# Two transformer blocks on one core: stacked query parts in differential attention, and a new order around the compression

## The chip, the cores and the metric

The kernel runs on one core of a Trainium2 chip. The metric is the device time of one execution in microseconds (us). A core has five engines that run their own instruction streams and meet only at semaphores: PE (TensorE, matmuls; PEld is its weight load), DVE (VectorE), ACT (ScalarE), POOL (GpSimd) and SP, which here only issues transfers.

## The reference, cut

Two blocks of a transformer, one after the other, on 512 positions of width 1024 in float32. The part that the change touches is the token mixing of the second block: differential attention and native sparse attention (NSA).

```python
def diff_attention(q, k, v, cos, sin, lam_params, head_gain, lam_init):   # 8 heads, 2 components of 64
    q = apply_rope(q, cos, sin)
    k = apply_rope(k, cos, sin)
...
        s = jnp.einsum('bqhcd,bkhcd->bhcqk', qb, k).astype(jnp.float32) * scale
        s = jnp.where(kpos[None, :] <= qpos[:, None], s, NEG_INF)
        p = jax.nn.softmax(s, axis=-1)
        a = p[:, :, 0] - lam * p[:, :, 1]
        return jnp.einsum('bhqk,bkhe->bqhe', a.astype(v.dtype), v)
...
def compress(x_raw, pos, w1, w2):            # 31 blocks of 32 positions, 2 groups
    blocks = x_raw[:, idx] + pos[:, None, :]
...
    return jax.nn.gelu(blocks @ w1) @ w2

def nsa(q, k_cmp, v_cmp, k_slc, v_slc, k_win, v_win, gate_logits, ...):   # 16 heads in 2 groups
    kc = compress(k_cmp, cmp_pos[0], cmp_w1[0], cmp_w2[0])
    vc = compress(v_cmp, cmp_pos[1], cmp_w1[1], cmp_w2[1])
    s = jnp.einsum('btgjd,bngd->btgjn', q, kc).astype(jnp.float32) * scale
    p_cmp = jnp.where(c_valid, jax.nn.softmax(jnp.where(c_valid, s, NEG_INF), axis=-1), 0.0)
    o_cmp = jnp.einsum('btgjn,bngd->btgjd', p_cmp.astype(dt), vc)
...
    o = g[..., 0:1] * o_cmp + g[..., 1:2] * o_slc + g[..., 2:3] * o_win
```

At 512 positions the sparse selection holds every block, and the window every earlier position, so both are causal attention with keys of their own.

## The kernel before

**Precision.** A float32 operand is split into a high part (a copy rounded to the matmul type, on ACT) and a low part (the operand less its high part, on DVE or POOL). A product is three matmuls, high x high, high x low and low x high, in the helper `three` (lines 642 to 645, so its matmuls carry those lines).

**Weights.** All weights are 307 chunks of 128 x 1024 in one stream. SP loads chunk n into one of 6 slots once chunk n-6 is used (lines 449 to 452), and then runs the swaps due at chunk n-6 (`swaps`). `split` on ACT (line 1227) makes the high part and `split` on DVE (line 1727) the low part, 5 chunks ahead (LEAD); each engine's place of the split is written out by hand. PE waits for the low part and tells SP when a chunk is used.

**Order.** Each engine's program is written out by hand, stage by stage, with semaphore waits on constants computed from a table of uses of the 8 PSUM banks. The stages in question:

- vda: the values of differential attention; ACT does its 8 splits and, at the fourth, the high parts of head 0 (`high_parts`), then both engines copy the values out of PSUM (lines 1572 and 2148).
- da: differential attention, 32 steps t (8 heads x 4 query tiles; tile i = t % 4 meets (i+1) x 128 keys). In step t PE does `values(t-2)`, `scores(t+2)`, `turn(t)` (transposes of the probabilities) and a share of nsf, a projection for NSA. ACT does the output copy of t-2 (line 1401), the high part of the turned probabilities (line 1397), every fourth step the high parts of the next head's queries and keys (lines 1440 and 1442) or values, and the exponentials of t+2. DVE combines the two softmaxes (lines 1929 to 1934), makes the low part and takes the maxima of t+2. POOL makes the low parts of queries, keys and values (lines 519, 523, 529). The splits of four chunks stand in steps 0, 9, 18 and 27. A head's queries lie in `Qst` with component m on its own 64 partitions and zeros on the others, high and low apart; keys in `Kst`, both components over 128 partitions. So a score tile is three matmuls and a mask.
- nst: one projection for NSA's values and gates; DVE then turns the two keys (`keys_out`, line 2173) and makes the low parts of the values (line 2185), in that order.
- rope_q and cmp: 8 query projections (24 matmuls of 512 columns each) with the compression between: `cmp_hidden` (64 matmuls of 62 columns, line 1021, for keys and for values), `cmp_keys`, `cmp_scores` (32 matmuls of 64 columns a group, line 1051), `cmp_vals`, `cmp_turn`. POOL adds up its inputs (line 569), stores the attention result to memory (line 578) and then loads the first weights of the values (`cw1v`, line 581) over it.
- nsa: 32 sparse units, with `unit_scores`, `unit_turn`, `unit_values`, and gate projections in halves between.

Of the kernel before, what the change touches and what calls it, by code (L numbers as in the profile page):

```python
# [7 lines left out]
F32 = mybir.dt.float32  # L8
# [91 lines left out]
def program(nc, t, out, stop=None):  # L100
# [9 lines left out]
    with ExitStack() as ctx:  # L110
# [109 lines left out]
        Qst = at("Qst", 32, [P, 2, 2, 2, SEQ], F32R)  # L220
        Kst = at("Kst", 80, [P, 2, 2, SEQ], F32R)
# [98 lines left out]
        st_lo = sem("st_lo")  # L320
        mx_done = sem("mx_done")
# [46 lines left out]
        TOTAL = 32  # L368

# [44 lines left out]
        def _(sp):  # L414
# [14 lines left out]
            def swaps(m):  # L429
# [9 lines left out]
                if 0 <= c < 8:  # L439
                    swap("rope_q", c, 6 + c % 2, c // 2, qn(c), qnr(c))  # L440
                if m == CHUNK0["nsf"] + 3 and on("nsf"):
# [24 lines left out]
        def _(pl):  # L466
# [43 lines left out]
            if on("da"):  # L510
                def qk_low(it, head):

                    u = head % 2
                    q = qkd[:, span(it, 2, head, 1), :].rearrange("p a n -> p (a n)")
                    for m in range(2):
                        own = slice(HD * m, HD * m + HD)
                        pool.drain()
                        pl.wait_ge(st_hi, it * 8 + (4 * head + m + 1))
                        pool.tensor_tensor(Qst[own, u, m, 1, :], q[own, :], Qst[own, u, m, 0, :], ALU.subtract).then_inc(st_lo, 1)
                    pool.drain()  # L520
                    pl.wait_ge(st_hi, it * 8 + (4 * head + 3))
                    k = qkd[:, span(it, 2, 8 + head, 1), :].rearrange("p a n -> p (a n)")
                    pool.tensor_tensor(Kst[:, u, 1, :], k, Kst[:, u, 0, :], ALU.subtract).then_inc(st_lo, 1)

                def v_low(it, head):
                    u = head % 2
                    pl.wait_ge(st_hi, it * 8 + (4 * head + 4))
# [6 lines left out]
                for m in range(2):  # L534
                    other = slice(HD * (1 - m), HD * (1 - m) + HD)
                    for u in range(2):
                        last = pool.memset(Qst[other, u, m, :, :].bitcast(F32), 0.0)
# [17 lines left out]
            if on("cmp"):  # L555
# [80 lines left out]
        def _(pe):  # L636
# [140 lines left out]
            def scores(t):  # L777
# [3 lines left out]
                if i == 0:  # L781
                    pe.wait_ge(st_lo, 4 * (t // 4) + 3)
                for m in range(2):
# [3 lines left out]
                    three(dst, Qst[:, u, m, 0, q], Qst[:, u, m, 1, q], Kst[:, u, 0, 0:w], Kst[:, u, 1, 0:w], True, False)  # L787
# [11 lines left out]
            def values(t):  # L799
# [3 lines left out]
                if t % 4 == 0:  # L803
                    pe.wait_ge(st_lo, 4 * (t // 4) + 4)
# [205 lines left out]
            if on("cmp"):  # L1010
# [72 lines left out]
            if on("nsa"):  # L1083
# [81 lines left out]
                gate_half(2)  # L1165
                cmp_turn(1)
                gate_half(3)
# [52 lines left out]
        def _(ac):  # L1220
# [183 lines left out]
            def nsf_out(c):  # L1404
                chunk_done("nsf", c)
                if c >= 2:
                    ac.wait_ge(st_lo, 4 * (4, 7)[c - 2] + 2)
# [3 lines left out]
            def attention():  # L1411
# [4 lines left out]
                for t in range(TOTAL):  # L1416
# [11 lines left out]
                    if nsf_ends(t) is not None:  # L1428
                        split(CHUNK0["nsf"] + nsf_ends(t) + LEAD)
# [3 lines left out]
            def high_parts(it, head, which):  # L1433

                u = head % 2
                if which == 0:
                    q = qkd[:, span(it, 2, head, 1), :].rearrange("p a n -> p (a n)")
                    for m in range(2):
                        own = slice(HD * m, HD * m + HD)
                        scalar.copy(Qst[own, u, m, 0, :], q[own, :]).then_inc(st_hi, 1)  # L1440
                    k = qkd[:, span(it, 2, 8 + head, 1), :].rearrange("p a n -> p (a n)")
                    scalar.copy(Kst[:, u, 0, :], k).then_inc(st_hi, 1)
# [121 lines left out]
            if on("vda"):  # L1564
                for c in range(KT):
# [26 lines left out]
            if on("cmp"):  # L1592
# [26 lines left out]
                for c in range(8):  # L1619
                    query(c)  # L1620
                    split(CHUNK0["rope_q"] + c + LEAD)
                    if c == 4:
# [3 lines left out]
                    if c == 1:  # L1626
                        hidden(0)
                    if c == 2:
# [895 lines left out]
```

## Time and profile before

| | us |
|---|---|
| median of 3 runs | 2065.59 |
| lowest and highest run | 2064.44 and 2072.13 |
| the profiled execution | 2070.47 |
| its span, first to last instruction | 2068.7 |
| PE, DVE, ACT, POOL busy in the span | 2013.2, 1045.1, 815.6, 274.3 |

The profile is of one execution, and all its times are us from the start of the span. Matmuls are pipelined: the duration of one is longer than the distance to the next start, and that distance is what one costs. The granted clock is that of PE, as a share of full speed.

### The profile page before, as it was taken

How to read it: one execution, taken by the hardware profiler on the slowest of the kernel's cores; microseconds unless marked ns; L12 is line 12 of the kernel's file. 1: busy time of each engine (PE TensorE's matmuls, PEld its weight loads, DVE VectorE, ACT ScalarE, POOL GpSimd, SP SyncE). 2: the span in 40 equal slices, each digit the busy share in tenths (PEclk: the TensorE clock that was granted, in tenths of full speed). 3: DMA queues.
4: the chain of work that ended last, by engine and by line, in shares of the span. 5: the costliest groups of instructions: out<-in, count | busy, mean ns of one | idle time of the engine just before them, and what ended most of it. 6: DMA issues, size and time to landing. Idle time of an engine off the chain costs nothing.

```text
span 2068.7 us, 25667 instructions
## 1 busy us (share of the span) xinstructions
PE 2013.2 (97%) x10244; PEld 1698.9 (82%) x10244; DVE 1045.1 (51%) x1607; ACT 815.6 (39%) x1483; POOL 274.3 (13%) x272
## 2 busy tenths in 40 slices
PE   6999999999999999999999999999999999999998
PEld 6887898888888888888987788788888888888887
DVE  5675565555354222333654776867665543222333
ACT  4442343334343222233324773465665332222332
POOL 1000000000000000000002443277762000000000
PEclk9999999999999999999999998999999999999999
DMA  5232233333323232322452034311215423333231
GB/s 194 82 94 70 77 118 101 93 101 93 101 64 130 92 102 92 102 92 72 148 148 82 21 92 159 92 47 49 60 47 188 123 91 93 101 93 100 93 101 71
DMA packets 58982, 200.13 MB, mean 97 GB/s; under 512 B 8080, under 2 KB 8112, under 8 KB 58480
## 3 DMA queue, kind: packets, MB, share of 16 engines
q1 hardware_dynamic: 53936, 178.29, 27.8%
q0 software_dynamic: 4928, 20.21, 2.9%
q8 instruction: 82, 1.34, 0.3%
q14 instruction: 36, 0.29, 0.1%
HBM read 181.16 MB, written 8.39 MB: 92 GB/s over the span
## 4 chain that ended last, share of the span: by engine, by line
PE 83%; DVE 7%; ACT 4%; DVEq 2%; DMA 2%; issue 1%; POOL 1%; SPq 0%; ACTq 0%
PE ps L643 25%; PE ps L645 25%; PE ps L644 25%; PE ps L1105 2%; DMA raw<-in_w_all 2%; DVE Wl L1727 1%; PE ps L1094 1%; DVE XN L1767 1%; PE ps L1021 1%; ACT Wh L1227 1%; PE ps L1095 1%; PE ps L1143 1%; PE ps L1142 1%; ACT XN L1260 1%; POOL PU L599 1%
## 5 line engine op out<-in xcount | busy, mean ns | idle before, releaser
L1727 DVE TENSOR_TENSOR Wl<-raw,Wh 128x1024 fp32r<-128x1024 f32 x307 | 376.6, 1230 | 758.0 <-ACT Wh L1227 757.1
L643 PE MATMUL ps<-HTh,Wh 128*128 128x512 f32 (+1 forms) x1728 | 650.9, 377 | 8.6 <-DVE HTl L1776 6.8
L645 PE MATMUL ps<-HTh,Wl 128*128 128x512 f32 (+1 forms) x1728 | 642.9, 372 | 0.0
L644 PE MATMUL ps<-HTl,Wh 128*128 128x512 f32 (+1 forms) x1728 | 642.8, 372 | 0.0
L1227 ACT CAST Wh<-raw 128x1024 fp32r<-128x1024 f32 x307 | 322.5, 1053 | 753.8 <-DMA raw<-in_w_all 753.8
L643 PEld LDWEIGHTS ps<-HTh,Wh 128*128 128x128 f32 x1728 | 328.4, 190 | 63.6 <-issue 9.6
L645 PEld LDWEIGHTS ps<-HTh,Wl 128*128 128x128 f32 x1728 | 327.6, 190 | 56.4
L644 PEld LDWEIGHTS ps<-HTl,Wh 128*128 128x128 f32 x1728 | 328.2, 190 | 53.5
L643 PE MATMUL ps<-Wh,Yh 128*128 128x512 f32 x528 | 205.8, 390 | 0.0
L645 PE MATMUL ps<-Wh,Yl 128*128 128x512 f32 x528 | 205.5, 389 | 0.0
L644 PE MATMUL ps<-Wl,Yh 128*128 128x512 f32 x528 | 205.4, 389 | 0.0
L599 POOL TENSOR_SCALAR PU<-PU,ugg 128x512 f32<-128x512 f32 (+3 forms) x128 | 138.2, 1097 | 92.7 <-DVE ugg L2291 92.7
L643 PE MATMUL ps<-Wh,HTh 128*128 128x512 f32 (+2 forms) x320 | 119.0, 372 | 1.8 <-ACT qkr L1487 1.8
L645 PE MATMUL ps<-Wh,HTl 128*128 128x512 f32 (+2 forms) x320 | 118.1, 369 | 0.0
L644 PE MATMUL ps<-Wl,HTh 128*128 128x512 f32 (+2 forms) x320 | 118.1, 369 | 0.0
L643 PEld LDWEIGHTS ps<-Wh,Yh 128*128 128x128 f32 x528 | 99.1, 188 | 20.6
L644 PEld LDWEIGHTS ps<-Wl,Yh 128*128 128x128 f32 x528 | 99.1, 188 | 20.5
L645 PEld LDWEIGHTS ps<-Wh,Yl 128*128 128x128 f32 x528 | 99.1, 188 | 20.4
L1647 ACT ACTIVATE PU<-ps,umx 128x512 f32<-128x512 f32 (+3 forms) x128 | 65.8, 527 | 50.3 <-DVE umx L2283 50.3
L643 PEld LDWEIGHTS ps<-Wh,HTh 128*128 128x128 f32 x320 | 60.2, 188 | 12.0 <-ACT qkr L1487 2.2
L645 PEld LDWEIGHTS ps<-Wh,HTl 128*128 128x128 f32 x320 | 60.2, 188 | 10.0
L644 PEld LDWEIGHTS ps<-Wl,HTh 128*128 128x128 f32 x320 | 60.3, 188 | 9.7
(281 smaller groups left out, 2373.4 us busy)
## 6 DMA issues: line engine op xcount, KB each, us to landing
raw<-in_w_all SPq DMA_DIRECT2D x307, 512.0 KB, 3.5
swp_d<-qkd SPq DMA_DIRECT2D x64, 64.0 KB, 2.8
g_dram<-gst SPq DMA_DIRECT2D x16, 256.0 KB, 3.9
ring<-g_dram POOLq DMA_DIRECT2D x16, 256.0 KB, 3.7
gpre<-in_g_pre POOLq DMA_DIRECT2D x5, 512.0 KB, 3.9
X<-in_x SPq DMA_DIRECT2D x4, 512.0 KB, 5.0
swp_r<-qkr SPq DMA_DIRECT2D x16, 128.0 KB, 2.3
cw1k<-in_cw POOLq DMA_DIRECT2D x1, 2048.0 KB, 12.4
```

The costliest lines, as they stand in the source:

```text
L599: last = pool.tensor_scalar(p, p, ugg[:, s % 2, i:i + 1], None, ALU.mult)
L643: tensor.matmul(dst, a_hi, b_hi, start=start, stop=False)
L644: tensor.matmul(dst, a_hi, b_lo, start=False, stop=False)
L645: return tensor.matmul(dst, a_lo, b_hi, start=False, stop=stop)
L1021: last = tensor.matmul(ps[kv][:, ht * 64:ht * 64 + 62], cw[:, j, ht * P:(ht + 1) * P], cA[:, kv, j, :], start=j == 0, stop=j == 15)
L1094: tensor.matmul(ps[b][:, o:o + w], q, ksh[:, m, g, 0:w], start=True, stop=False)
L1095: tensor.matmul(ps[b][:, o:o + w], q, ksl[:, m, g, 0:w], start=False, stop=False)
L1105: return tensor.transpose(dst, p[:, a:a + P], ident[:])
L1142: tensor.matmul(ps[b][:, k * P:], v, AUh[:, o:o + w], start=False, stop=False)
L1227: scalar.copy(Wh[:, s, :], raw[:, s, :]).then_inc(w_hi, 1)
L1647: last = scalar.activation(PU[:, (s + 1) % 2, SCORE_AT[i]:SCORE_AT[i] + w], ps[b][:, o:o + w], ACT.Exp, bias=umx[:, s % 2, i:i + 1], accum ...
L1727: vector.tensor_tensor(Wl[:, s, :], raw[:, s, :], Wh[:, s, :], ALU.subtract).then_inc(w_lo, 1)
```

## The change

The queries of a component are stacked: high parts on its own 64 partitions, low parts on the other 64. The keys' high parts lie on both halves (the second by a transfer, `k_twin`), their low parts on the own half beside zeros. Two matmuls then hold the three products. In da the splits move to steps 2, 6, 10, 18, 26 (ACT) and 6, 10, 14, 22, 30 (DVE), one of them from vda. Around the compression the order of every engine changes, and the stores of the attention result and the load of `cw1v` move from POOL's queue to SP's. The diff, cut to its core:

```diff
-        Qst = at("Qst", 32, [P, 2, 2, 2, SEQ], F32R)
-        Kst = at("Kst", 80, [P, 2, 2, SEQ], F32R)
+        Qst = at("Qst", 32, [P, 2, 2, SEQ], F32R)
+        Kh = at("Kh", 40, [P, 2, 2, SEQ], F32R)
+        Kl = at("Kl", 80, [P, 2, 2, SEQ], F32R)
...
+        TWIN_AT = {CHUNK0["vda"] + 4: (0,), CHUNK0["vda"] + 7: (1,), CHUNK0["nsf"]: (2, 3), CHUNK0["nsf"] + 1: (4, 5),
+                   CHUNK0["nsf"] + 2: (6, 7)}
+        HIGH_AT = (2, 6, 10, 18, 26)
+        LOW_AT = (6, 10, 14, 22, 30)
...
+                if m in TWIN_AT and on("da"):
+                    for head in TWIN_AT[m]:
+                        u = head % 2
+                        sp.wait_ge(st_hi, 5 * head + 4)
+                        for comp in range(2):
...
+                            sp.dma_start(Kh[other, u, comp, :].bitcast(F32), Kh[own, u, comp, :].bitcast(F32)).then_inc(k_twin, 16)
...
+                if m == CHUNK0["nst"] + 2 and on("cmp"):
+                    for tt in range(TT):
+                        sp.wait_ge(da_fin, tt + 1)
+                        sp.dma_start(y_dram[tt], YD[:, tt, :]).then_inc(yd_out, 16)
+                if m == CHUNK0["rope_q"] + 1 and on("cmp"):
+                    sp.wait_ge(yd_out, 16 * TT)
+                    sp.dma_start(cw1v[:].rearrange("p j n -> p (j n)"), t["cw1"][1]).then_inc(in_cwv, 16)
...
# POOL, low parts of a head
-                        pool.tensor_tensor(Qst[own, u, m, 1, :], q[own, :], Qst[own, u, m, 0, :], ALU.subtract).then_inc(st_lo, 1)
+                        pool.tensor_tensor(Qst[other, u, m, :], q[own, :], Qst[own, u, m, :], ALU.subtract).then_inc(st_lo, 1)
...
-                    pool.tensor_tensor(Kst[:, u, 1, :], k, Kst[:, u, 0, :], ALU.subtract).then_inc(st_lo, 1)
+                    for m in range(2):
...
+                        pool.tensor_tensor(Kl[own, u, m, :], k[own, :], Kh[own, u, m, :], ALU.subtract).then_inc(st_lo, 1)
...
# POOL, compression
-                for tt in range(TT):
-                    pl.wait_ge(da_fin, tt + 1)
-                    pl.dma_start(y_dram[tt], YD[:, tt, :]).then_inc(yd_out, 16)
                 inputs(1)
-                pl.wait_ge(yd_out, 16 * TT)
-                load(cw1v[:].rearrange("p j n -> p (j n)"), t["cw1"][1], in_cwv)
...
# PE, scores(t)
+                    pe.wait_ge(k_twin, 32 * (t // 4) + 32)
...
-                    three(dst, Qst[:, u, m, 0, q], Qst[:, u, m, 1, q], Kst[:, u, 0, 0:w], Kst[:, u, 1, 0:w], True, False)
+                    tensor.matmul(dst, Qst[:, u, m, q], Kh[:, u, m, 0:w], start=True, stop=False)
+                    tensor.matmul(dst, Qst[:, u, m, q], Kl[:, u, m, 0:w], start=False, stop=False)
...
# PE, compression
                 rope_q(1)
+                rope_q(2)
                 cmp_hidden(0)
-                rope_q(2)
+                rope_q(3)
                 cmp_keys()
-                rope_q(3)
+                cmp_hidden(1)
                 pe.wait_ge(free[7], FREED["rope_q"][7] + 2)
                 cmp_scores(0)
-                cmp_hidden(1)
                 rope_q(4)
...
+                pe.wait_ge(ks_lo, 1)
+                unit_scores(0)
                 pe.wait_ge(free[7], FREED["rope_q"][7] + 4)
                 cmp_scores(1)
-                pe.wait_ge(ks_lo, 1)
-                unit_scores(0)
                 gate_half(0)
                 unit_scores(1)
                 gate_half(1)
                 gate_half(2)
+                gate_half(3)
                 cmp_turn(1)
-                gate_half(3)
...
# ACT
-                    if nsf_ends(t) is not None:
-                        split(CHUNK0["nsf"] + nsf_ends(t) + LEAD)
+                    if t in HIGH_AT:
+                        split(CHUNK0["vda"] + 7 + HIGH_AT.index(t) + LEAD)
...
-                    scalar.copy(Kst[:, u, 0, :], k).then_inc(st_hi, 1)
+                    for m in range(2):
+                        own = slice(HD * m, HD * m + HD)
+                        scalar.copy(Kh[own, u, m, :], k[own, :]).then_inc(st_hi, 1)
...
-                for c in range(KT):
+                for c in range(7):
                     split(CHUNK0["vda"] + c + LEAD)
...
# DVE
-                    if exists(t - 1) and nsf_ends(t - 1) is not None:
-                        split(CHUNK0["nsf"] + nsf_ends(t - 1) + LEAD)
+                    if t in LOW_AT:
+                        split(CHUNK0["vda"] + 7 + LOW_AT.index(t) + LEAD)
...
-                splits_t("vda")
+                splits_t("vda", 7)
...
                 split(CHUNK0["nst"] + 1 + LEAD)
-                keys_out(1)
-                vector.drain().then_inc(ks_f, 1)
...
                     last.then_inc(free[tt], 1)
+                keys_out(1)
+                vector.drain().then_inc(ks_f, 1)
...
                 for c in range(8):
-                    split(CHUNK0["rope_q"] + c + LEAD)
...
-                    if c == 5:
+                    if c == 2:
                         ve.wait_ge(ks_hi, 1)
...
+                    if c == 3:
+                        spread_hidden()
+                        cmp_shift(0)
...
+                    split(CHUNK0["rope_q"] + c + LEAD)
...
-                cmp_shift(1)
                 unit_max(0)
                 turn_query(7)
                 unit_gate(0)
+                cmp_shift(1)
+                unit_max(1)
+                gate_out(0)
                 cmp_weigh(1)
-                gate_out(0)
                 split(CHUNK0["nsa"] + LEAD)
-                unit_max(1)
                 split(CHUNK0["nsa"] + 1 + LEAD)
+                gate_out(1)
                 cmp_low(1)
-                gate_out(1)
```

ACT's steps around the compression are moved to fit (the copy `ksh` from the fifth projection to the second, `hidden` and `cmp_keys` one projection later, `unit_exps(0)` ahead of `cmp_exp(1)`).

## Rows read from the trace of the kernel before

**Rows 1.** The page, part 1: busy us, share of the span, instructions.

```profile
PE 2013.2 (97%) x10244; PEld 1698.9 (82%) x10244; DVE 1045.1 (51%) x1607; ACT 815.6 (39%) x1483; POOL 274.3 (13%) x272
```

**Rows 2.** Windows, two stages: us; PE, PEld, DVE, ACT, POOL busy; clock, DMA share, GB/s.

```profile
1121.92:1228.25 106.33, 99.23 (x672) 83.10 (x672) 80.92 (x199) 77.87 (x229) 42.68 (x31) 0.98 0.16 50
1241.77:1340.74 98.97, 93.97 (x487) 80.00 (x485) 69.25 (x103) 35.47 (x67) 24.83 (x25) 0.90 0.40 122
```

**Rows 3.** What PE waited for from 1080 to 1350: total, times, longest.

```profile
PE ps L796 <- DVE Pb L1934: 4.6, 5, 2.1
PE ps L643 <- ACT YD L1401: 2.5, 4, 0.9
PE ps L1021 <- DVE vhl L2185: 1.4, 1, 1.4
PE ps L643 <- DVE gst L2310: 1.3, 1, 1.3
PE ps L643 <- DVE vd L2148: 1.2, 1, 1.2
```

**Rows 4.** Windows: narrow matmuls of keys, of values, scores of the second group.

```profile
1254.24:1265.73 11.49, 11.49 (x64) 11.49 (x65) 9.10 (x13) 2.33 (x2) 9.78 (x9) 0.60 0.44 102
1283.84:1290.96 7.12, 7.12 (x67) 7.12 (x66) 4.28 (x6) 2.31 (x2) 0.00 (x0) 1.00 0.01 2
1315.45:1319.96 4.51, 4.51 (x33) 4.51 (x33) 4.34 (x9) 2.17 (x2) 0.00 (x0) 0.79 0.62 174
```

**Rows 5.** Timeline of PE: start, us; third score matmul, and the mask behind it.

```profile
1186.94 0.27 PE L645 MATMUL ps<-Kst,Qst 128*128 128x128 f32 x1
1187.06 0.23 PE L788 MATMUL ps<-band,identb 128*128 128x128 bf16 x1
...
1193.15 0.34 PE L645 MATMUL ps<-Kst,Qst 128*128 128x384 f32 x1
1193.33 0.23 PE L788 MATMUL ps<-band,identb 128*128 128x128 bf16 x1
...
1196.93 0.40 PE L645 MATMUL ps<-Kst,Qst 128*128 128x512 f32 x1
1197.17 0.23 PE L788 MATMUL ps<-band,identb 128*128 128x128 bf16 x1
```

**Rows 6.** Timeline of ACT: a head's query copies.

```profile
1153.92 1.26 ACT L1440 CAST Qst<-qkd 64x512 fp32r<-64x512 f32 x2
```

**Rows 7.** Timeline of POOL: a head's low parts, and a later key subtraction.

```profile
1154.62 1.29 POOL L519 TENSOR_TENSOR Qst<-qkd,Qst 64x512 fp32r<-64x512 f32 x1 [3.39 <-ACT Qst L1440]
...
1157.51 1.56 POOL L523 TENSOR_TENSOR Kst<-qkd,Kst 128x512 fp32r<-128x512 f32 x1 [0.16 <-issue]
...
1170.95 1.28 POOL L523 TENSOR_TENSOR Kst<-qkd,Kst 128x512 fp32r<-128x512 f32 x1 [0.16 <-issue]
```

**Rows 8.** Timeline of PE: that head's first score.

```profile
1160.59 0.27 PE L643 MATMUL ps<-Kst,Qst 128*128 128x128 f32 x1
```

**Rows 9.** Timeline of SP: issue of four swaps.

```profile
1253.88 2.41 SPq L427 DMA_DIRECT2D qnr<-qn  x4
```

**Rows 10.** DMA issues: KB each, median us to landing.

```profile
swp_r<-qkr SPq DMA_DIRECT2D x16, 128.0 KB, 2.3
...
cw1k<-in_cw POOLq DMA_DIRECT2D x1, 2048.0 KB, 12.4
cw1v<-in_cw POOLq DMA_DIRECT2D x1, 2048.0 KB, 8.3
swp_n<-kraw SPq DMA_DIRECT2D x8, 64.0 KB, 8.1
```

**Rows 11.** Timeline of DVE: gate operation twice, and the value parts.

```profile
1171.18 1.07 DVE L1931 SCALAR_TENSOR_TENSOR gg<-rs,nlam,rr 128x1 f32<-128x1 f32 x1
...
1174.58 0.22 DVE L1931 SCALAR_TENSOR_TENSOR gg<-rs,nlam,rr 128x1 f32<-128x1 f32 x1
...
1253.61 1.68 DVE L2185 TENSOR_TENSOR vhl<-ps,vhl 128x128 fp32r<-128x128 f32 x8
```

More of the change, by code:

```diff
@@ L320, in program @@
         st_lo = sem("st_lo")
+        k_twin = sem("k_twin")
         mx_done = sem("mx_done")
@@ L440, in swaps @@
                     swap("rope_q", c, 6 + c % 2, c // 2, qn(c), qnr(c))
+                if m in TWIN_AT and on("da"):
[3 more added lines that the diff above has]
+                        for comp in range(2):
+                            own = slice(HD * comp, HD * comp + HD)
+                            other = slice(HD * (1 - comp), HD * (1 - comp) + HD)
+                            sp.dma_start(Kh[other, u, comp, :].bitcast(F32), Kh[own, u, comp, :].bitcast(F32)).then_inc(k_twin, 16)
                 if m == CHUNK0["nsf"] + 3 and on("nsf"):
@@ L515, in qk_low @@
                     for m in range(2):
+                        own, other = slice(HD * m, HD * m + HD), slice(HD * (1 - m), HD * (1 - m) + HD)
+                        pool.drain()
+                        pl.wait_ge(st_hi, 5 * head + m + 1)
+                        pool.tensor_tensor(Qst[other, u, m, :], q[own, :], Qst[own, u, m, :], ALU.subtract).then_inc(st_lo, 1)
+                    k = qkd[:, span(it, 2, 8 + head, 1), :].rearrange("p a n -> p (a n)")
+                    for m in range(2):
                         own = slice(HD * m, HD * m + HD)
                         pool.drain()
-                        pl.wait_ge(st_hi, it * 8 + (4 * head + m + 1))
-                        pool.tensor_tensor(Qst[own, u, m, 1, :], q[own, :], Qst[own, u, m, 0, :], ALU.subtract).then_inc(st_lo, 1)
-                    pool.drain()
-                    pl.wait_ge(st_hi, it * 8 + (4 * head + 3))
-                    k = qkd[:, span(it, 2, 8 + head, 1), :].rearrange("p a n -> p (a n)")
-                    pool.tensor_tensor(Kst[:, u, 1, :], k, Kst[:, u, 0, :], ALU.subtract).then_inc(st_lo, 1)
+                        pl.wait_ge(st_hi, 5 * head + m + 3)
+                        pool.tensor_tensor(Kl[own, u, m, :], k[own, :], Kh[own, u, m, :], ALU.subtract).then_inc(st_lo, 1)
                 def v_low(it, head):
                     u = head % 2
-                    pl.wait_ge(st_hi, it * 8 + (4 * head + 4))
+                    pool.drain()
+                    pl.wait_ge(st_hi, 5 * head + 5)
                     by_tile = lambda a: a.rearrange("p (t n) -> p t n", t=TT)
@@ L536, in _ @@
                     for u in range(2):
-                        last = pool.memset(Qst[other, u, m, :, :].bitcast(F32), 0.0)
+                        last = pool.memset(Kl[other, u, m, :].bitcast(F32), 0.0)
                 last.then_inc(st_zero, 1)
@@ L803, in values @@
                 if t % 4 == 0:
-                    pe.wait_ge(st_lo, 4 * (t // 4) + 4)
+                    pe.wait_ge(st_lo, 5 * (t // 4) + 5)
                 bank_free("da", 4 + u, t // 2 + 1)
@@ L1406, in nsf_out @@
                 if c >= 2:
-                    ac.wait_ge(st_lo, 4 * (4, 7)[c - 2] + 2)
+                    ac.wait_ge(st_lo, 5 * (4, 7)[c - 2] + 2)
                 dst = kcv[:, c, :] if c < 2 else kraw[:, c - 2, :]
@@ L1439, in high_parts @@
                         own = slice(HD * m, HD * m + HD)
-                        scalar.copy(Qst[own, u, m, 0, :], q[own, :]).then_inc(st_hi, 1)
+                        scalar.copy(Qst[own, u, m, :], q[own, :]).then_inc(st_hi, 1)
                     k = qkd[:, span(it, 2, 8 + head, 1), :].rearrange("p a n -> p (a n)")
-                    scalar.copy(Kst[:, u, 0, :], k).then_inc(st_hi, 1)
+                    for m in range(2):
+                        own = slice(HD * m, HD * m + HD)
+                        scalar.copy(Kh[own, u, m, :], k[own, :]).then_inc(st_hi, 1)
                 else:
@@ L1621, in _ @@
                     split(CHUNK0["rope_q"] + c + LEAD)
-                    if c == 4:
+                    if c == 1:
                         ac.wait_ge(cm_a, 2)
@@ L1625, in _ @@
                         scalar.copy(ksh[:].rearrange("p a g n -> p (a g n)"), ksw[:].rearrange("p a g n -> p (a g n)")).then_inc(ks_hi, 1)
-                    if c == 1:
+                    if c == 2:
                         hidden(0)
-                    if c == 2:
+                    if c == 3:
                         cmp_keys()
-                    if c == 3:
+                        hidden(1)
                         cmp_exp(0)
-                        hidden(1)
                     if c == 6:
@@ L1664, in head_low @@
                     scalar.copy(olo[HD:P, :], ps[6][HD:P, :]).then_inc(o_low, 1)
+                unit_exps(0)
                 cmp_exp(1)
-                unit_exps(0)
                 split(CHUNK0["nsa"] + LEAD)
```

8 lines of the change are left out of this document (3 added, 5 removed).

## The prediction

> **What bounds the kernel now.** I read the page's busy shares first: TensorE is busy 97% of the span [rows 1]. The change touches two stages, so I cut the span there. The attention stage takes 106.33 us, with TensorE busy 99.23, DVE 80.92, ACT 77.87, POOL 42.68; the stage from the first query projection to the first turned sparse unit takes 98.97 us, with TensorE busy 93.97 at a mean granted clock of 0.90 [rows 2]. The reader is to see that in both TensorE is the bound, and that it loses time in two ways. One is idling: 7.1 us and 5.0 us (stage less busy time). The other is the clock: it has two levels, 1.2 and 2.4 GHz, so a mean of 0.90 is 20% of 98.97 us at the lower one, which is 9.9 us lost; 0.98 over 106.33 us loses 2.1. The list of waits names what TensorE waited for: in attention the probabilities on DVE (4.6) and the output copies on ACT (2.5), one wait of 1.2 ahead of it, and 1.4 ahead of the compression [rows 3]. The windows over the compression show what that last wait cost: the same 64 narrow matmuls took 11.49 us at clock 0.60 for the keys, after the wait, and 7.12 us at 1.00 for the values, with no wait ahead; the 32 scores of the second group, after a short wait, ran at 0.79 [rows 4]. Behind the attention TensorE's order is a chain without slack, so what these stages save, the run saves.
>
> **Attention: what goes.** Each score tile drops its third matmul. What one costs is the distance to the next start: 0.24 us at 512 columns, 0.18 at 384, 0.12 at 128 [rows 5]; 256 lies between the last two, and I take 0.12. There are 16 of each width: 16 x 0.66 = 10.6 us of TensorE. The weight split that now stands ahead of the first scores moves into attention, so the 1.2 us wait goes; the split after the first unit, which lies on DVE between a maximum and the next probabilities (the longest wait, 2.1 [rows 3], and the half clock behind it), moves to places where its weights have long landed.
>
> **Attention: what comes.** ACT copies K in two halves. Q's two such halves take 1.26 [rows 6], today's K copy about half of that, so a head adds 0.63, eight 5.1, and one more split 1.05: ACT goes from 77.9 to 84. POOL subtracts K in two pieces; its operations start 1.45 apart (two steps lie between 1154.62 and 1157.51) [rows 7], so eight more cost 11.6, and it goes to 54. DVE takes one split more, 82. TensorE needs 99.23 - 10.6 - 2.1 = 86.5. It stays the bound, but with ACT 3% behind its idle time will not vanish.
>
> What is late next is the hand-over of a head. Today Q's copy starts at 1153.92 [rows 6], POOL's third subtraction ends at 1159.07 [rows 7], and TensorE uses it at 1160.59 [rows 8]: 1.5 spare. After the change TensorE asks earlier by the two score pairs in between (2 x 0.18 + 2 x 0.24 = 0.84), 5.8 after the copy starts, and POOL ends its fourth at 0.70 + 3 x 1.45 + 1.28 = 6.3: a new wait of 0.5, seven heads, 3.5 us. The twin copy of K runs beside it: K's halves are done at 2.5, the second issue is 0.6 later [rows 9], and 128 KB of this kind land in 2.3 [rows 10]: 5.4, hidden by 0.4. SP waits there for ACT, and behind it in its queue stand only raw loads that are due a chunk later. The five splits on ACT now stand right ahead of the Q copies and push them by 0 to 1.05 each; I take 0.6, 3 us. The drain at the end I leave at 2 us. So 8.5 us of waits take the place of 7.1 + 1.2, and the clock loss of 2.1 goes: 10.6 + 8.3 + 2.1 - 8.5 = 12.5.
>
> From this comes off what POOL does to DVE. One of DVE's tiny gate operations takes 0.22 alone and 1.07 when it starts inside a POOL subtraction, and then it ends with that (1172.25 against 1172.23) [rows 7, 11]: 0.85 a hit. Eight more POOL operations make between 0 and 8 more hits, 0 to 6.8 us; most of today's 32 hit nothing on the path, so I take two or three, 2 us. Attention gains 10.5, between 3 and 15.
>
> The Trainium skill, page SBUF — State Buffer, section "Who interferes with whom", has a rule for it: a DVE operation with two SBUF inputs and a GpSimd operation that reads SBUF share one port pair, and the second to come waits for the whole of the first. The trace agrees (1.07 against 0.22). Read strictly it speaks against this change, since POOL is given more such operations; if every added one met a DVE operation on the path, attention would gain 5.7 in place of 10.5.
>
> **Compression to the first units.** TensorE's work is the same; only order changes. The key compression goes behind a third query projection, so the wait of 1.4 on the value parts goes (they also move ahead of the second key on DVE). Without that wait I expect it at full clock, like the values' half: 7.1 for 11.5, and the projection behind it at full clock too. The first unit's scores go ahead of the second group's scores, which waited for the last query's copy. ksl (one DVE operation of 2048 columns) and the gate work move ahead on DVE, which is busy 69 of 99 us and has room there. At the full clock and without idling the stage would lose 9.9 + 5.0 = 14.9. What stays: the gate copy that holds the bank (1.3 [rows 3]), and the second turn, which has lost its cover: with the fourth gate half now ahead of it, its copies on ACT and DVE stand between it and the first unit; by the nearest row, 1.4. The stage gains 12.2, between 5 and 15.
>
> The value weights move from POOL's queue to SP's, behind a swap that waits for the second key. That key ended at 1253.6 and now stands behind 1.7 us of value parts [rows 11]; with four swaps at 0.6 [rows 9] the load is issued at 1257.7 and lands 8.3 to 12.4 later [rows 10], by 1270.1. TensorE asks for it after four projections of 24 x 0.23, 7.1 and 0.5: 1241.8 + 29.7 = 1271.5. It is hidden, by 1.4 to 5.5 us. The raw loads behind it in the queue are due 5.5 us apart and have that time. The stores of the attention result also go to SP; they cost nothing while no load is due, and POOL, rid of them, adds up the second input earlier.
>
> **Sum.** 10.5 + 12.2 = 22.7. The profiled execution took 2070.47 us (span 2068.7, 1.8 around it), so it would take 2047.8; that execution lies 4.9 above the median of the runs, 2065.59, so I forecast 2043 there.
>
> **Rivals.** (A) POOL becomes the bound of attention. Its place is DVE's gate operations and the hand-over: all eight added subtractions hit (6.8, not 2) and the hand-over costs 1.2 a head, not 0.5 (5 more). Attention gains 1 to 3, the total is 15: 2051. For it: the 1.07 row and ACT's 3%; against: POOL is busy only half of the stage. The page's rule above is this case's mechanism. (B) The clock falls without the wait, because the matmuls are narrow, or because the value weights are late and TensorE waits there. Then the compression stays at 11.5, the projection behind it stays slow, and 6.5 of the 12.2 are not had: 2049.5. For it: only 1.4 us of cover; against: 7.12 us of narrow matmuls at 1.00. (C) The saved matmuls are hidden: A and B together, or attention paced by ACT all through: 9 us gained, 2056.5, within what a measurement of this kernel tells from no change (0.5%, 10 us). (D) Slower: the twin lands as the swaps of the last keys did, in 8.1 us [rows 10], not 2.3. Then each of seven heads waits 2.5 + 0.6 + 8.1 - 5.8 = 5.4 in place of 0.5, 34 us more: 2077. It turns slower from a landing of 6.4 us on (22.7 / 7 = 3.2 more a head). For it: nothing but that row; against: those swaps ran beside the 2 MB load of the key weights, and DMA is 16% busy in attention.
>
> **How the numbers follow.** Forecast 0.57, A 0.13, B 0.12, C 0.11, D 0.07. Forecast, A and B are faster by over 0.5%: 0.82; C is the same, D slower. The range goes from both stages at their best (30 us, 2036, and runs that differ by some us) up to C's edge: 2032 to 2056; C's half and D lie outside.
>
> **What would show it.** Right: the attention stage at some 96 us with two lines of score matmuls for three, short waits of TensorE at a head's first score on POOL; narrow matmuls of both compressions at 1.00, and a stage of some 87 us. Wrong: waits of several us on the twin (D), DVE gate rows of 1 us in every head (A), a clock of 0.5 in the compression (B), a wait on the value weights.

## The result, and the profile of the changed kernel

The changed kernel takes 2056.14 us (median of 6 runs, 2053.6 to 2058.01) against 2068.07 for the kernel before in the same comparison: a ratio of 0.9945, with a 95% interval from 0.993 to 0.9961. That is 0.55% faster, some 11 to 12 us, half of the 22.6 us that the forecast of 2043 stood for, and 0.1 us above the upper end of its range. The runs of the kernel before lie in two groups (of the 25 beside the first four experiments, 18 between 2063.0 and 2065.9 us and 7 between 2069.5 and 2070.9), and its profiled execution, at 2070.47, is of the upper one.

The page's busy shares hardly move; they answer to [rows 1]:

```profile
PE 1995.7 (97%) x10180; PEld 1683.5 (82%) x10180; DVE 1047.1 (51%) x1607; ACT 818.0 (40%) x1489; POOL 277.6 (13%) x275
```

The windows say where the time went. First the stage between attention and the query projections (nst) in the kernel before, which the rows ahead of the prediction don't hold; then attention, nst and the compression up to the first turned unit in the changed kernel (columns as in [rows 2], to which the first and the last answer):

```profile
1228.31:1241.77 13.46, 13.46 (x99) 13.46 (x98) 10.79 (x7) 7.69 (x7) 9.02 (x9) 1.00 0.38 119
```

```profile
1119.70:1229.05 109.35, 92.94 (x610) 75.82 (x608) 82.41 (x198) 84.14 (x238) 51.70 (x38) 0.96 0.22 66
1229.05:1243.46 14.41, 14.41 (x97) 14.41 (x98) 11.71 (x8) 7.68 (x7) 10.67 (x11) 0.93 0.37 110
1243.46:1328.37 84.91, 82.98 (x486) 71.87 (x485) 69.99 (x103) 33.09 (x65) 18.16 (x18) 1.00 0.45 143
```

Measured to the first nst matmul, attention took 106.39 before. So the span's 12.5 us (2068.7 to 2056.2) are: the first score 2.2 earlier (1121.92 to 1119.70), attention **3.0 longer**, nst 1.0 longer, the compression **14.1 shorter**, all behind it 0.1 shorter. Between these two executions the compression did a little more than forecast (12.2); e2, below, bears on how much of that is the low clock of the one execution of before. Attention, which was to give 10.5, took time.

The waits of TensorE, in attention and then from the query projections to the first turned unit (total, times, longest; to set against [rows 3]):

```profile
PE ps L818 <- DVE Pb L1957: 8.8, 9, 1.5
PE ps L663 <- ACT YD L1423: 7.2, 8, 1.0
```

```profile
PE ps L1127 <- DVE CAl L2269: 1.1, 1, 1.1
PE ps L663 <- DVE gst L2332: 0.9, 1, 0.9
```

In attention the same two waits stand as before, on the probabilities and on the output copy, but 16.0 us of them in place of 7.1. There is none on POOL's parts or on the twin. In the compression the waits on the value parts and the queries are gone.

Two places of a head show them; the first wait comes back at 1.0 us in five heads, the second at 0.8 in four. First ACT's timeline at the end of a head, then TensorE's (start, us; behind the row the idle time before it and what ended it):

```profile
1175.22 0.59 ACT L1419 CAST ATdh<-ps 128x512 fp32r<-128x512 f32 x1 [1.85 <-PE ps L818]
1175.71 1.26 ACT L1462 CAST Qst<-qkd 64x512 fp32r<-64x512 f32 x2
1176.99 1.26 ACT L1466 CAST Kh<-qkd 64x512 fp32r<-64x512 f32 x2
1178.28 0.47 ACT L1410 ACTIVATE Pb<-ps,nmx 128x256 f32<-128x256 f32 x1
...
1179.19 0.37 ACT L1423 ACTIVATE YD<-ps,rr 128x128 f32<-128x128 f32 x1
```

```profile
1179.61 0.33 PE L663 MATMUL ps<-Vst,ATdh 128*128 128x128 f32 x1 [1.02 <-ACT YD L1423]
```

ACT waits for the turned probabilities, then runs without a gap: their high part, the query copies, the key copies (1.26 where [rows 6]'s head had one copy of 0.62), two exponentials, and only then the output copy that frees the one bank for TensorE's next values. TensorE waits 1.02 for it. The second place is DVE's weight split, and TensorE behind it:

```profile
1198.00 1.58 DVE L1750 TENSOR_TENSOR Wl<-raw,Wh 128x1024 fp32r<-128x1024 f32 x1
...
1200.03 0.75 DVE L1957 SCALAR_TENSOR_TENSOR Pb<-Pb,gg 128x512 f32<-128x512 f32 x1
```

```profile
1200.83 0.66 PE L818 MATMUL ps<-ident,Pb 128*128 128x128 f32 x4 [0.83 <-DVE Pb L1957]
```

The split stands between a maximum and the widest probabilities of the head. Those come late, and TensorE waits 0.83. POOL has a share in this: the split takes 1.57 or 1.58 us in the four heads with this wait and 1.22 in the fifth place, and in the head shown it starts inside a value subtraction of POOL:

```profile
1196.79 1.71 POOL L554 TENSOR_TENSOR Vst<-vd,Vst 128x512 fp32r<-128x512 f32 x1 [1.30 <-ACT Vst L1470]
```

### The profile page after: what moved, and what is told of

It reads as the page before. It is cut to its first block, busy times and chain, and to the rows that moved or that the text cites. A ratio compares the mean times of both kernels' runs of the same rounds, so it can differ in the third digit from the quotient of the medians.

```text
span 2056.2 us, 25586 instructions
## 1 busy us (share of the span) xinstructions
PE 1995.7 (97%) x10180; PEld 1683.5 (82%) x10180; DVE 1047.1 (51%) x1607; ACT 818.0 (40%) x1489; POOL 277.6 (13%) x275
## 4 chain that ended last, share of the span: by engine, by line
PE 84%; DVE 6%; ACT 5%; DVEq 1%; DMA 1%; issue 1%; POOL 1%; SPq 0%; ACTq 0%
PE ps L663 25%; PE ps L665 25%; PE ps L664 25%; PE ps L1127 2%; DMA raw<-in_w_all 1%; PE ps L1116 1%; DVE XN L1790 1%; PE ps L1117 1%; PE ps L1165 1%; PE ps L1164 1%; PE ps L1043 1%; ACT Wh L1249 1%; DVE Wl L1750 1%; ACT XN L1282 1%; POOL PU L619 1%
```

## The experiments

The theory after this reading: a head is a chain that goes round through TensorE, DVE and ACT, so matmuls taken off TensorE return as waits (**the chain**); ACT's copies and DVE's split each make it longer. The rivals: POOL's added subtractions slow DVE (**POOL**), or attention pays and something else hides it. The runs are called e1 to e12, in their order. "Attention" below is always the time from the first score to the first nst matmul.

**One part at a time.** First, only the new order around the compression, attention as before:

```diff
-        Qst = at("Qst", 32, [P, 2, 2, SEQ], F32R)
-        Kh = at("Kh", 40, [P, 2, 2, SEQ], F32R)
-        Kl = at("Kl", 80, [P, 2, 2, SEQ], F32R)
+        Qst = at("Qst", 32, [P, 2, 2, 2, SEQ], F32R)
+        Kst = at("Kst", 80, [P, 2, 2, SEQ], F32R)
...
-                for c in range(7):
+                for c in range(KT):
                     split(CHUNK0["vda"] + c + LEAD)
...
```

> Before, with only the new order around the compression (attention as it was). Theory of separate parts: the stage from the first query projection to the first turned unit stays at 85 us as in the changed kernel, attention at some 106, so the run gains 13 to 15 us on before (ratio 0.993 to 0.994), more than the whole change does. If the compression's gain rests on what the attention part did (weights split earlier), the stage is 90 or more and the gain under 9.

Measured (e1): 2055.72 us, ratio 0.9948 (0.9929 to 0.9967). Attention, and the stage from the first query projection to the first turned unit:

```profile
1120.85:1227.20 106.35, 99.27 (x672) 83.14 (x673) 80.83 (x199) 77.85 (x229) 42.63 (x31) 0.98 0.16 51
...
1240.66:1325.57 84.91, 82.95 (x486) 71.86 (x485) 71.39 (x104) 33.02 (x65) 19.74 (x19) 1.00 0.45 145
```

The stage is where the theory of separate parts put it, 84.91 us, at full clock. The run's gain, 9.4 us between the medians and 11 by the ratio, is below the 13 to 15 expected, which its interval (7 to 15 us) doesn't rule out.

Then only the attention part, the compression in its old order:

```diff
                 rope_q(0)
                 rope_q(1)
-                rope_q(2)
                 cmp_hidden(0)
+                rope_q(2)
...
```

> Before, with only the attention part (stacked queries, moved splits); the compression in its old order. Theory of separate parts: attention at 109 us, the rest as before, the run 0 to 4 us slower than before. If the attention part pays and only its neighbour hides that, the run is 5 or more us faster.

Measured (e2): 2066.82 us, ratio 1.0011 (0.9995 to 1.0027); attention 109.12. The parts are separate. The new order gives all that the change gives (0.9948 alone, 0.9945 together), the attention part nothing that can be measured. From the first query projection to the first turned unit, in the old order:

```profile
1243.83:1337.57 93.74, 86.53 (x486) 73.42 (x485) 67.96 (x102) 35.45 (x67) 20.75 (x23) 0.96 0.41 129
```

That is 5.2 us less than in the profiled execution of before (98.97 at 0.90 [rows 2]), with the same order there. In the new order the stage takes 84.9 us at a clock of 1.00 in each of the eleven traces that have it. So some 5 of the 14.1 us above may be the low clock of one execution; against e2's trace the new order gives 8.8, which fits e1's runs.

**The matmuls alone.** The kernel before without its third score matmul; the products of the queries' low parts are left out.

```diff
-                    three(dst, Qst[:, u, m, 0, q], Qst[:, u, m, 1, q], Kst[:, u, 0, 0:w], Kst[:, u, 1, 0:w], True, False)
+                    tensor.matmul(dst, Qst[:, u, m, 0, q], Kst[:, u, 0, 0:w], start=True, stop=False)
+                    tensor.matmul(dst, Qst[:, u, m, 0, q], Kst[:, u, 1, 0:w], start=False, stop=False)
```

> Before, with the third score matmul left out in attention and nothing put in its place (the products of the queries' low parts are left out, so this is the price of the matmuls alone). If TensorE bounds attention, as the prediction had it: 10.6 us less, the stage at 96. If the chain through ACT and DVE paces a head even without the added copies: under 5 us less, the stage at 102 or more, and new waits of TensorE on Pb and YD take the rest. Between these, each has a share.

Measured (e3): 2065.05 us, ratio 0.9999 (0.9982 to 1.0015). Attention, nst and the compression, and TensorE's waits in attention:

```profile
1119.11:1223.15 104.04, 91.70 (x609) 75.31 (x609) 81.15 (x199) 78.06 (x229) 41.73 (x31) 0.97 0.16 52
1223.15:1238.36 15.21, 15.21 (x97) 15.21 (x98) 12.51 (x8) 7.68 (x7) 11.27 (x12) 0.87 0.32 105
1238.36:1340.50 102.14, 95.12 (x486) 81.66 (x485) 67.59 (x102) 35.45 (x67) 20.52 (x22) 0.88 0.37 118
```

```profile
PE ps L797 <- DVE Pb L1935: 8.3, 9, 2.3
PE ps L643 <- ACT YD L1402: 3.8, 8, 0.9
```

This is the decisive run. Ten us of matmuls leave TensorE, nothing is added anywhere, and attention gets 2.35 us shorter: the waits on Pb and YD rise from 7.1 to 12.1, and TensorE's busy time falls by only 7.5 us (99.2 in [rows 2], 91.7 here). Of the 2.8 us between that and the 10.3 of the matmuls (below), some 1 us is the clock (0.97 for 0.98); the rest stays open. In this execution what was won is lost behind attention, where TensorE's clock is lower than in the profiled execution of before (0.87 for 1.00, 0.88 for 0.90): nst is 1.8 longer, the compression 3.2. The old order of the compression varies, though (93.74 us in e2), and the ten runs of this kernel reach from 2062 to 2074, so it is not shown that the shorter attention causes this.

**ACT's copies.** Two ways to take them out of the chain. First the query copies one step earlier in the changed kernel (the last argument 2 stands for the key copies alone, 3 for the query copies alone):

```diff
                     if t % 4 == 3 and exists(t + 5):
-                        high_parts(0, t // 4 + 2, 0)
+                        high_parts(0, t // 4 + 2, 2)
                     if exists(t + 2):
                         exps(t + 2)
+                    if t % 4 == 2 and exists(t + 6):
+                        high_parts(0, t // 4 + 2, 3)
```

> The changed kernel, with ACT's two query copies of a head moved from its last step to the end of the step before, so that the key copies alone (1.26 in place of 2.52 us) stand between the turned probabilities and the output copy. If the copies on ACT make TensorE wait (theory: ACT's chain): the wait of 1.0 on YD goes in 7 heads, the stage comes down by 4 to 7 us to 102 to 105. If POOL's extra subtractions slowing DVE, or the DVE split, set a head's time (rivals): the stage stays within 1.5 us of 109.

Measured (e4): 2062.74 us, ratio 0.9984 (0.9973 to 0.9995), attention 113.23, slower than the changed kernel and outside both expectations. The wait on YD fell from 7.2 to 3.4 us, but the one on Pb rose from 8.8 to 12.8. The rows of POOL, DVE and TensorE at one such place:

```profile
1204.23 1.26 POOL L541 TENSOR_TENSOR Qst<-qkd,Qst 64x512 fp32r<-64x512 f32 x1 [1.46 <-ACT Qst L1464]
```

```profile
1204.30 1.74 DVE L1960 SCALAR_TENSOR_TENSOR Pb<-Pb,gg 128x512 f32<-128x512 f32 x1
```

```profile
1206.10 0.91 PE L818 MATMUL ps<-ident,Pb 128*128 128x128 f32 x4 [1.83 <-DVE Pb L1960]
```

POOL now starts its query subtraction 0.07 us before DVE's widest probabilities, which the split had made late; they take 1.74 in place of 0.75, and TensorE waits 1.83 in place of 0.83. So POOL can make TensorE wait, when one of its operations meets DVE on the chain. In sum, though, TensorE waits no longer than in the changed kernel (16.2 us for 16.0); the 3.9 us more are its busy time, 96.76 for 92.94, at a clock of 0.92 for 0.96:

```profile
1121.12:1234.35 113.23, 96.76 (x610) 79.72 (x608) 84.07 (x198) 84.12 (x238) 51.11 (x38) 0.92 0.22 64
```

Second, the key copies one step later, the queries where they were:

```diff
                     if t % 4 == 3 and exists(t + 5):
-                        high_parts(0, t // 4 + 2, 0)
+                        high_parts(0, t // 4 + 2, 3)
                     if exists(t + 2):
                         exps(t + 2)
+                    if t % 4 == 0 and t and exists(t + 4):
+                        high_parts(0, t // 4 + 1, 2)
```

> The changed kernel, with the key copies of a head moved on ACT from its last step (between turned probabilities and output copy) to the end of the next step; the query copies stay, so POOL starts when it did. ACT's chain: the wait of 1.0 on YD in each head goes, attention 102 to 105 (from 109.4), the run 4 to 7 us faster than the changed kernel. If POOL's collisions with DVE or the DVE split set a head's time: 108 to 111, with longer waits on Pb for those on YD.

Measured (e5): 2055.98 us, ratio 0.9956 (0.9941 to 0.9971), attention 106.73, 2.6 less and between the two expectations; the run is not faster than the changed kernel. The waits:

```profile
PE ps L808 <- POOL Kl L547: 8.1, 6, 1.4
PE ps L818 <- DVE Pb L1960: 5.8, 7, 1.5
PE ps L663 <- ACT YD L1423: 1.4, 3, 0.5
```

The wait on YD is nearly gone, as the chain had it, but POOL's low parts of the keys now come 1.35 late in six heads: the hand-over that the prediction had named, though here the edit itself makes it, since it gives POOL the keys a step later.

**DVE's split.** In the changed kernel it goes from ahead of the widest probabilities to behind them and behind the low part that follows:

```diff
-        LOW_AT = (6, 10, 14, 22, 30)
+        LOW_AT = (7, 11, 15, 23, 31)
...
                     if exists(t - 1):
                         low(t - 1)
+                    if t in LOW_AT:
+                        split(CHUNK0["vda"] + 7 + LOW_AT.index(t) + LEAD)
                     if exists(t + 2):
                         maxima(t + 2)
-                    if t in LOW_AT:
-                        split(CHUNK0["vda"] + 7 + LOW_AT.index(t) + LEAD)
```

> The changed kernel, with DVE's five weight splits moved from ahead of the fourth tile's probabilities to behind them (step 3 of a head, ahead of the maxima). If the split's place sets the wait on Pb: the wait of 0.83 goes in four heads, attention 105 to 107. If ACT's chain or POOL paces the heads: the wait moves to YD and attention stays at 108 to 110.

Measured (e6): 2052.4 us, ratio 0.9941 (0.9924 to 0.9958). Attention and its waits:

```profile
1119.33:1222.49 103.16, 91.73 (x609) 74.79 (x608) 84.65 (x198) 83.90 (x238) 51.88 (x38) 0.97 0.23 70
```

```profile
PE ps L818 <- DVE Pb L1957: 7.2, 10, 1.4
PE ps L663 <- ACT YD L1423: 4.1, 8, 1.0
```

Attention is 6.2 us shorter, for five splits, and below both expectations: the place of a 1.2 us operation in DVE's order cost more than half of what the saved matmuls take (10.3 us, below). Of the 6.2, 4.7 are waits (1.6 on Pb and 3.1 on YD), and most of the rest is busy time of TensorE, at 0.97 for 0.96. Behind the probabilities the five splits take 1.21 us each again, so some of the gain is POOL's share; how much was not separated. With it, and the key copies later:

> Both moves together. If the two waits stand one behind the other in a head's chain: the gains add up, attention 97 to 101. If each hides the other, or a third thing (POOL against DVE) comes next: 101 to 105.

Measured (e7, the edits of e5 and e6 together): 2052.76 us, ratio 0.9945 (0.9927 to 0.9963), attention 105.62. The gains don't add up, and the stage is longer than with e6 alone and just above both expectations: the wait on Kl stays (8.7 us in 6 heads) and takes more than those on YD and Pb gave.

**POOL.** Its two key subtractions of a head cut to 8 of 512 columns; the low parts of the keys are left out but for these.

```diff
-                        last = pool.memset(Kl[other, u, m, :].bitcast(F32), 0.0)
+                        last = pool.memset(Kl[:, u, m, :].bitcast(F32), 0.0)
...
-                        pool.tensor_tensor(Kl[own, u, m, :], k[own, :], Kh[own, u, m, :], ALU.subtract).then_inc(st_lo, 1)
+                        pool.tensor_tensor(Kl[own, u, m, 0:8], k[own, 0:8], Kh[own, u, m, 0:8], ALU.subtract).then_inc(st_lo, 1)
```

> The changed kernel with POOL's two key subtractions of a head cut to 8 of 512 columns (the low parts of the keys are left out but for these), so that POOL does 3 full operations a head and not 5, fewer than the 4 of before. If POOL's collisions with DVE set a head's time: DVE's gate operation falls from 0.9 to 0.22 and attention by 4 us or more, to 105 or less. If ACT's chain does: attention stays within 1.5 us of 109.4.

Measured (e8): 2057.39 us, ratio 0.9963 (0.995 to 0.9976). DVE's gate operation in attention, of the kernel before, of the changed kernel and of this one (two of its 32 lie outside the rows' window; count, busy us, mean ns), then the stage:

```profile
L1931 DVE SCALAR_TENSOR_TENSOR gg<-rs,nlam,rr 128x1 f32<-128x1 f32 x32 | 10.5, 330 | 2.4
```

```profile
L1954 DVE SCALAR_TENSOR_TENSOR gg<-rs,nlam,rr 128x1 f32<-128x1 f32 x32 | 12.6, 394 | 2.4
```

```profile
L1954 DVE SCALAR_TENSOR_TENSOR gg<-rs,nlam,rr 128x1 f32<-128x1 f32 x30 | 7.6, 253 | 2.2
```

```profile
1120.54:1229.32 108.78, 91.85 (x609) 75.02 (x608) 77.67 (x198) 83.91 (x238) 34.62 (x38) 0.97 0.23 67
```

The collisions of the key subtractions are real, 32 x 141 ns or 4.5 us of DVE time, and worth at most 0.6 us of the stage; TensorE's waits on Pb and YD are not shorter (16.7 us for 16.0). Where these collisions fall in the changed kernel, DVE has slack. The value subtraction that meets the split is still there in this run.

**All waits together.** With both found, the split behind the probabilities makes these come earlier, so that the early query copies no longer bring POOL down on them. ACT's splits move to a head's first step, away from the early copies:

```diff
-        HIGH_AT = (2, 6, 10, 18, 26)
+        HIGH_AT = (4, 8, 12, 20, 28)
```

Here (e9) this edit stands with those of e4 and e6:

> The changed kernel with the DVE splits behind the fourth tile's probabilities (as in e6_low_late), ACT's query copies one step earlier (as in e4_q_early) and ACT's splits moved to a head's first step. If both of the chain's waits were found (ACT's copies, DVE's split) and POOL's hand-over gets more room because the query parts start earlier: attention 97 to 100, no waits on Kl. If POOL's query subtractions now collide with DVE's probabilities as in e4: waits of about 1 on Pb in each head, 102 to 106.

Measured (e9): **2045.71 us**, ratio 0.9897 (0.9877 to 0.9916). Attention, nst and attention's waits:

```profile
1121.11:1218.30 97.19, 91.32 (x610) 74.22 (x608) 80.68 (x198) 83.04 (x238) 56.04 (x38) 0.97 0.26 74
1218.30:1233.97 15.67, 15.67 (x97) 15.67 (x98) 12.97 (x9) 7.67 (x7) 11.45 (x12) 0.84 0.32 104
```

```profile
PE ps L818 <- DVE Pb L1960: 5.1, 6, 1.5
PE ps L663 <- ACT YD L1423: 0.5, 1, 0.5
```

Attention comes down by 12.2 us to 97.19, near the 96 of the prediction, with every matmul, copy and subtraction of the change still there. The run's interval lies clear of the changed kernel's: this version beats that kernel too. The move of ACT's splits by itself, on top of e6:

> e6_low_late with only ACT's splits moved from a head's third step to its first. If the ACT split ahead of the copies has a share in the wait on YD: attention 1 to 3 us below e6 (103.2). If the copies alone make it: within 1 us of e6.

Measured (e10): 2050.52 us, ratio 0.992 (0.9898 to 0.9941).

```profile
1119.93:1220.50 100.57, 89.78 (x609) 72.69 (x608) 83.57 (x198) 83.97 (x238) 52.28 (x38) 1.00 0.25 72
```

The stage is 2.6 shorter than e6, but the waits (5.5 on Pb and 5.0 on YD) only 0.8; the rest is TensorE's busy time, at a clock of 1.00 for 0.97. How much the splits' place itself has in it stays open.

**The stacking by itself.** The old attention (three matmuls, one key copy) with the splits placed as in e6:

```diff
-                    if nsf_ends(t) is not None:
-                        split(CHUNK0["nsf"] + nsf_ends(t) + LEAD)
+                    if t in HIGH_AT:
+                        split(CHUNK0["vda"] + 7 + HIGH_AT.index(t) + LEAD)
...
-                splits_t("vda")
+                splits_t("vda", 7)
...
```

> The new order around the compression, with attention in its old form (three score matmuls, one key copy) but the weight splits placed as in e6_low_late. This prices the stacking by itself, against e6 (attention 103.2). If the two matmuls are worth their copies: 105 to 107 here, so 2 to 4 us for the stacking. If the stacking gives nothing once the splits are well placed: 102.5 to 104.

Measured (e11): 2050.64 us, ratio 0.9923 (0.9899 to 0.9948), attention 102.79 against 103.16 in e6: as the times stand, the stacking gives nothing there.

```profile
1119.55:1222.34 102.79, 97.33 (x674) 81.93 (x672) 83.83 (x198) 79.49 (x231) 42.00 (x31) 1.00 0.16 52
```

But this stage ran at a clock of 1.00 and e6's at 0.97, by which e6 lost some 3 us. What the stacking gives there at one clock is not shown. And the old attention with all three moves of e9 (the edits of e4, e6 and the new HIGH_AT):

> The same three moves as in e9_q_early_low_late (DVE splits behind the fourth tile's probabilities, query copies a step earlier, ACT splits in a head's first step) with attention in its old form: three score matmuls, one key copy, four subtractions on POOL. Against e9 (attention 97.2) it prices the stacking where no other wait stands in the chain. If TensorE then bounds both: 100 to 103 here, so 3 to 6 us for the stacking, still not the 10.6 of the matmuls, since ACT and DVE come next. If the three moves alone made e9: 96 to 98.

Measured (e12): 2048.24 us, ratio 0.9904 (0.9884 to 0.9924).

```profile
1120.93:1221.54 100.61, 95.83 (x674) 81.87 (x672) 80.34 (x198) 78.75 (x231) 45.56 (x31) 1.00 0.17 54
```

Against 97.19 in e9 the stacking is worth 3.4 us of the stage, once nothing else is late, and that with e9 at a clock of 0.97 and this run at 1.00. In the run's time the two can't be told apart (their intervals overlap); in its trace e9 loses 2.2 us in nst to the clock.

## Why the prediction was wrong, and what was right in it

**The compression: right in its order, too high in its price.** The key compression ran at full clock without its wait, 7.06 us, the values' after it 7.15, and the second group's scores 3.55 in place of 4.51 [rows 4]:

```profile
1259.80:1266.86 7.06, 7.06 (x65) 7.06 (x64) 6.46 (x10) 3.09 (x4) 0.00 (x0) 1.00 0.85 274
1272.82:1279.97 7.15, 7.15 (x67) 7.15 (x66) 1.15 (x2) 1.65 (x4) 0.00 (x0) 1.00 0.38 112
1308.81:1312.36 3.55, 3.55 (x34) 3.55 (x34) 3.34 (x6) 1.66 (x7) 0.00 (x0) 1.00 0.61 202
```

What stays is what was named: the gate copy (0.9 for the 1.3 put down) and the second turn behind the fourth gate half (1.1 for 1.4). The value weights were in time. SP's row, and the two transfers (KB each, us to landing):

```profile
1260.66 0.58 SPq L465 DMA_DIRECT2D cw1v<-in_cw  x1
```

```profile
Kh<-Kh SPq DMA_DIRECT2D x16, 128.0 KB, 2.3
...
cw1v<-in_cw SPq DMA_DIRECT2D x1, 2048.0 KB, 9.4
```

Issued at 1260.66 and 9.4 long, they landed at 1270.06, 2.8 before TensorE asked at 1272.82. Rival B fell with that, and D with the other row: the twin took 2.3, not 8.1.

The 12.2 us are another matter. They were read off one execution of before that lies 4.9 us above the median, and 9.9 us of clock loss went into them. In e2 the old order, with no wait on the value parts, loses less: its 64 key matmuls run at full clock and the stage takes 93.74. In the runs the gain was 9 to 11 us (e1). And the sum took off the 4.9 as if the changed kernel had them too; as far as they were this clock, they were counted twice, which two traces suggest and no run was made to show. Nor does the wait on the value parts alone bring the lower clock. e3 lacks it too, and there the values' narrow matmuls, 7.12 us in [rows 4], ran at half of it, after a wait of 0.7 ahead of the 32 scores before them; in e2 the same wait was followed by the full clock:

```profile
1273.09:1286.53 13.44, 13.44 (x65) 13.44 (x65) 4.33 (x7) 2.31 (x2) 0.00 (x0) 0.50 0.01 1
```

**Attention: the sizes of the work were right.** ACT came to 84.1 (84 forecast), DVE to 82.4 (82), POOL to 51.7 (54). The matmuls were worth what was said: from the start of a tile's first score to its mask, the medians fall by 0.12, 0.12, 0.18 and 0.23, so 16 x 0.645 = 10.3 us.

**The step that failed** is "It stays the bound", and with it the sum that followed: matmuls credited in full, waits added up one by one at 8.5 us, the clock's 2.1 won back. Measured were 16.0 us of waits, and a mean clock of 0.96, by which 8% of the stage ran at half speed: some 4 us lost where none was expected. Attention's bound is not one engine's work but the way round: turned probabilities, copies and exponentials on ACT, output copy, values, scores, maxima, probabilities. In the kernel before, ACT and DVE are idle a quarter of the stage, and TensorE, though busy 93% of it, doesn't set its length by itself. e3 shows it: 10.3 us less work, 2.35 less time. Of the 8.9 us of waits that the change added, 5.0 come with the matmuls' going alone (e3); the other 3.9 come with the added copies and the splits' new places. e9 and e12 show the rest: with most of the waits taken out in both, the same saving is worth 3.4 us, by an estimate from the two mean clocks some 6 at one clock, still not ten. "ACT 3% behind" was the warning, read as a matter of totals; what counts is the longest stretch of ACT between two hand-overs, 2.5 us of copies and 0.9 of exponentials in one step of four.

**The second term that failed** is the split's place. It was booked as pure gain, since the weights have "long landed". What a split on an in-order engine costs hangs on what stands behind it: here the widest probabilities, 6.2 us (e6, with POOL's share in the split).

**POOL.** The hand-over wait of 0.5 a head didn't come. In the head shown POOL was done 6.6 us after the query copies began (6.3 forecast), but TensorE asked after 7.7 and not 5.8, having waited 1.0 for the output copy on the way; in e5, which moved the keys, the wait came at 1.35. The 2 us for collisions came on DVE, whose gate operations took 2.1 more than before (12.6 for 10.5), but e8 puts their price in the stage at 0.6 or less, so rival A's mechanism did not decide here; in e4 it made waits of 1.8 in four heads. The Trainium skill's rule on the shared ports (page SBUF — State Buffer, section "Who interferes with whom") is that a DVE operation with two SBUF inputs contends with a GpSimd operation that reads SBUF, and that the shared pair is an exclusive lock. e4's row agrees (1.74 against 0.75); the means of e8, 394 against 253 ns a gate operation, fit it without showing a single hit. The rule says what a hit costs; whether a hit is on the chain has to be read from the order.

**The rivals.** C was nearest, with 2056.5, but in part by luck: it puts two ways to 9 us together, A with B, or attention paced by ACT all through, and shows no sum for the second. What happened has something of the second, but TensorE's waits lie on DVE (8.8 us) as well as on ACT (7.2), and ACT is busy only 84 of 109 us. In A the sum is off: its two terms, 4.8 and 5, leave attention 0.7 and not 1 to 3, so its total is 13 and not 15.

## What to carry to other kernels

When work is taken off the busiest engine, first follow one period of the loop through all engines: if the chain of hand-overs is about as long as the engine's own work, the saving turns into waits, and a run with the work simply left out prices that before anything is rebuilt. A clock loss that is read off one execution is not yet a gain to be had: look at a second trace first. Work that may stand anywhere (weight splits, copies for later) belongs behind the operation that another engine is about to wait for, not ahead of it. Take such waits out together: e4 and e5 each moved a wait to another place, and e9 came to 97 us, with 3.4 of it from the stacking and the rest from the moves.

## What was not expected of the hardware

Nearly the same waits at a stage's end were followed by a lower clock in one trace and by the full clock in another. e6 ends attention with waits of 1.3, 0.2 and 0.5, and the 14 us of matmuls behind it, which wait for nothing, run at 0.84:

```profile
1222.49:1238.22 15.73, 15.73 (x98) 15.73 (x98) 13.03 (x9) 7.67 (x7) 11.42 (x12) 0.84 0.30 102
```

e10 ends it with 1.2, 0.2 and 0.5, and the same matmuls run at 1.00:

```profile
1220.50:1233.96 13.46, 13.46 (x99) 13.46 (x98) 10.79 (x8) 7.68 (x7) 9.80 (x10) 1.00 0.39 118
```

So they do in the kernel before, which ends attention with 1.3, 0.2 and 0.5. The difference is 2.3 us, as much as many of the edits gave. What decides it stays open; no run was made for it.
